# Weights of a two-layer block model, stored on the host in the order in which the kernel's transfers read them

**Trace summary.** The page is one execution under the profiler, slowest core; times in us unless marked ns, Lnnn a source line. Parts: engine busy times, 40 slices in busy tenths (PEclk is TensorE's granted clock), DMA queues, the critical chain, the costliest instruction groups (busy, mean ns, idle before and its releaser), DMA issues. The chain is left out here.

```text
span 3715.1 us, 29955 instructions
## 1 busy us (share of the span) xinstructions
PE 3076.0 (83%) x7692; PEld 1327.7 (36%) x7692; DVE 2225.1 (60%) x4968; ACT 1038.3 (28%) x3101; POOL 1271.7 (34%) x1104
## 2 busy tenths in 40 slices
PE   7989669889997787777777999978999777778776
PEld 2344334334443232232223444434444223223222
DVE  4320466656666676676664343865666677667667
ACT  1011341323333333333331100232333233333332
POOL 0000120444344445545540000243444444544553
PEclk8999779899999999999998999999999999999999
DMA  9921204999999999999995112799999999999998
GB/s 347 344 89 68 56 11 172 383 392 416 416 419 418 418 392 422 422 411 421 422 422 225 68 46 68 263 393 394 416 416 420 422 418 404 422 422 412 422 422 333
DMA packets 236867, 1229.91 MB, mean 331 GB/s; under 512 B 20065, under 2 KB 53601, under 8 KB 105116
## 3 DMA queue, kind: packets, MB, share of 16 engines
q0 software_dynamic: 147456, 1073.81, 70.1%
q1 hardware_dynamic: 86976, 150.65, 11.5%
q10 hardware_dynamic: 2332, 4.22, 0.3%
HBM read 1222.28 MB, written 6.32 MB: 331 GB/s over the span
## 5 line engine op out<-in xcount | busy, mean ns | idle before, releaser
L1437 PE MATMUL psum<-weight_ring,ctx_cols 128*128 128x512 f32 x2048 | 954.7, 610 | 235.2 <-ACT ctx_cols L1314 235.1
L1181 DVE CUSTOM_DVE_ANT_0 weight_ring<-weight_ring,xm_rows 128x1024 f32<-128x1024 f32 x512 | 625.3, 1226 | 359.0 <-DMA weight_ring<-in_peer_uv,current 323.1
L1138 POOL DMA_INDIRECT weight_ring<-in_peer_uv,current x480 | 570.3, 1188 | 682.7 <-PE psum L1437 618.4
L1437 PEld LDWEIGHTS psum<-weight_ring,ctx_cols 128*128 128x128 f32 x2048 | 376.9, 192 | 776.9 <-issue 388.3
L1437 PE MATMUL psum<-rows_ring,ctx_cols 128*128 128x512 f32 x1024 | 504.4, 616 | 107.8 <-ACT ctx_cols L1314 107.8
L1437 PE MATMUL psum<-mod_rows,ctx_cols 128*128 128x512 f32 x1024 | 505.1, 617 | 104.7 <-ACT ctx_cols L1314 104.6
L1306 ACT ACTIVATE dots<-dots 128x2 f32<-128x2 f32 x512 | 104.1, 203 | 1709.3 <-DVE dots L1181 1709.3
L1181 DVE CUSTOM_DVE_ANT_0 rows_ring<-rows_ring,xm_rows 128x1024 f32<-128x1024 f32 x256 | 314.6, 1229 | 232.7 <-DMA rows_ring<-in_peer_uv,current 209.2
L1181 DVE CUSTOM_DVE_ANT_0 mod_rows<-mod_rows,xm_rows 128x1024 f32<-128x1024 f32 x256 | 313.8, 1226 | 226.5 <-DMA mod_rows<-in_peer_uv,current 207.5
L1138 POOL DMA_INDIRECT rows_ring<-in_peer_uv,current x240 | 285.1, 1188 | 320.4 <-PE psum L1437 285.9
L1138 POOL DMA_INDIRECT mod_rows<-in_peer_uv,current x240 | 281.3, 1172 | 319.2 <-PE psum L1437 278.1
(11 more groups left out here) (218 smaller groups left out, 2740.9 us busy)
## 6 DMA issues: line engine op xcount, KB each, us to landing
wq<-in_peer_wq SPq DMA_DIRECT2D x32, 1024.0 KB, 25.1
weight_ring<-in_mod_w SPq DMA_DIRECT2D x12, 2048.0 KB, 14.5
front_ring<-in_mod_w SPq DMA_DIRECT2D x12, 2048.0 KB, 15.0
weight_ring<-in_hy_w_in SPq DMA_DIRECT2D x6, 2048.0 KB, 7.8
weight_ring<-in_ab_w_in SPq DMA_DIRECT2D x5, 2048.0 KB, 8.0
weight_ring<-in_peer_uv,current POOLq DMA_INDIRECT x480, 12.4
spectrum_saved<-cols ACTq DMA_DIRECT2D x16, 256.0 KB, 5.9
weight_ring<-in_ab_w_out SPq DMA_DIRECT2D x2, 2048.0 KB, 8.4
```

Source lines behind the costliest of these rows:

```text
L1138: pool.indirect_dma_start(out=ring[slot], out_offset=None, in_=table, in_offset=bass.IndirectOffsetOnAxis(ap=index, axis=0)).then_inc(m.ro ...
L1181: dve.tensor_tensor_reduce(out=u, in0=u, in1=m.xm[:, t, :], scale=1.0, scalar=0.0, op0=ALU.mult, op1=ALU.add, accum_out=dots[:, n % RING:n ...
L1437: mm = pe.matmul(m.psum[:, 2 * (t % 2) + half, :], diagonal[:, slot, :], v_part[slot][:, half * HALF:(half + 1) * HALF], start=False, stop ...
```

**Starting point.**

- median of 3 runs: 3721.3 us (3715.66 to 3722.86)
- the profiled execution: 3716.89 us, span 3715.1 us
- TensorE matmul / VectorE / ScalarE / GpSimd busy: 83% / 60% / 28% / 34% of the span
- HBM read, mean over the span: 1222.28 MB, 331 GB/s
- TensorE's wait ahead of the 384 matmuls of `hy_w_in`: 0.7 us
- TensorE's wait ahead of the 128 + 192 matmuls of `ab_w_in`: 0.7 us
- TensorE's wait ahead of the first 192 matmuls of `mod_w`: 16.6 us, for transfers of `mod_w`
- `mod_w`, 24 loads of 2 MB, median from issue to landing: 14.5 and 15.0 us (two rings)
- `wq`, 32 loads of 1 MB: 25.1 us
- `hy_w_in`, 6 loads of 2 MB: 7.8 us

**Task.**

```
mod = silu(c) @ mod_w[i] + mod_b[i]                 # mod_w[i]: 1024 x 6144
p   = h @ ab_w_in            (layer 0, 1024 x 2560)   y = mixed @ ab_w_out   (1024 x 1024)
z   = h @ hy_w_in + hy_b_in  (layer 1, 1024 x 3072)   y = conved @ hy_w_out  (1024 x 1024)

def peer(h, wq, keys, u_tab, v_tab):                # wq: 1024 x 2048
    q = (xt @ wq).reshape(n_tok, 8, 2, 128)
    s = einsum('nhpd,hpkd->nhpk', q, keys)          # then top 16 of 128, twice; top 16 of 256
    act = gelu(einsum('nd,nhkd->nhk', xb, u_tab[ib]))
    return einsum('nhk,nhkd->nd', gate * act, v_tab[ib])   # 128 experts for each token
```

**Patch.** The host stores `mod_w`, `ab_w_in`, `ab_w_out`, `hy_w_in`, `hy_w_out` and `peer_wq` in blocks of the shape [partition, k, column], so that a partition's part of a block is one contiguous piece: 16 KB for the blocks of 2 MB (pieces of 2 KB before) and 8 KB for a pair of `wq` (pieces of 1 KB before). In SBUF the tile `wq` changes from [P, KT, 512] to [P, 2, KT, 256], so each half is contiguous there too, and the matmuls take their operands from the new places. What is loaded, when, and what is computed stay.

```diff
 def load_query_weights(m, sp, a, layer, pair):
     half = pair % 2
-    sp.dma_start(m.wq[:, :, half * 2 * P:(half + 1) * 2 * P],
-                 feature_major(a["peer_wq"][layer])[:, :, pair * 2 * P:(pair + 1) * 2 * P]).then_inc(m.query_weights_landed[half], 16)
+    sp.dma_start(m.wq[:, half], a["peer_wq"][layer, pair]).then_inc(m.query_weights_landed[half], 16)
...
-def block_of(weights, n):
-
-    return weights[:, :, n * HALF:(n + 1) * HALF]
...
-def feature_major(weights):
-    return weights.rearrange("(k p) n -> p k n", p=P)
...
 def modulation_block(a, b):
-    weights = a["mod_w"][b // MOD_BLOCKS].rearrange("(p k) n -> p k n", k=KT)
-    return block_of(weights, b % MOD_BLOCKS)
+    return a["mod_w"][b // MOD_BLOCKS, b % MOD_BLOCKS]
...
-                    load_block(m, sp, PROJECT_FIRST + n, block_of(feature_major(a["ab_w_in"][0]), n))
+                    load_block(m, sp, PROJECT_FIRST + n, a["ab_w_in"][n])
...
-        m.wq = sb("wq", [P, KT, HALF])
+        m.wq = sb("wq", [P, 2, KT, 2 * P])
...
-                load_block(m, sp, HYENA_FIRST + n, block_of(weights, n))
+                load_block(m, sp, HYENA_FIRST + n, a["hy_w_in"][n])
...
-                mm = pe.matmul(m.psum[:, 6, :], m.cols[:, k, 0:P], m.wq[:, k, :], start=k == 0, stop=k == KT - 1)
+                mm = pe.matmul(m.psum[:, 6, :].rearrange("p (h n) -> p h n", h=2), m.cols[:, k, 0:P], m.wq[:, :, k, :],
+                               start=k == 0, stop=k == KT - 1)
...
-                mm = pe.matmul(m.psum[:, 4 + hp % 2, 0:3 * P], m.wq[:, k, hp % 4 * P:(hp % 4 + 1) * P], m.cols[:, k, P:SEQ],
+                mm = pe.matmul(m.psum[:, 4 + hp % 2, 0:3 * P], m.wq[:, hp // 2 % 2, k, hp % 2 * P:(hp % 2 + 1) * P], m.cols[:, k, P:SEQ],
...
+def column_blocks(weights, width):
+
+    return weights.reshape(KT, P, -1, width).transpose(2, 1, 0, 3)
...
+    for name in ("ab_w_in", "ab_w_out", "hy_w_in", "hy_w_out"):
+        arrays[name] = column_blocks(g[name][0], HALF)
+    arrays["peer_wq"] = np.stack([column_blocks(weights, 2 * P) for weights in g["peer_wq"]])
+    arrays["mod_w"] = g["mod_w"].reshape(2, P, KT, MOD_BLOCKS, HALF).transpose(0, 3, 1, 2, 4)
```

More of the change, by code:

```diff
@@ L506, in project @@
     blocks = 5
-    weights = feature_major(a["ab_w_in"][0])
     products = [(0, "q", f) for f in range(4)] + [(1, part, f) for f in range(4) for part in ("k", "kc")]
@@ L521, in _ @@
                 if n < blocks:
-                    load_block(m, sp, PROJECT_FIRST + n, block_of(weights, n))
+                    load_block(m, sp, PROJECT_FIRST + n, a["ab_w_in"][n])
                 else:
-                    load_block(m, sp, RESIDUAL_FIRST[0] + n - blocks, block_of(feature_major(a["ab_w_out"][0]), n - blocks))
+                    load_block(m, sp, RESIDUAL_FIRST[0] + n - blocks, a["ab_w_out"][n - blocks])
         @block.vector
@@ L1127, in _ @@
                 load_mod_row(m, sp, 0, 2)
-                load_block(m, sp, HYENA_FIRST, block_of(feature_major(a["hy_w_in"][0]), 0))
+                load_block(m, sp, HYENA_FIRST, a["hy_w_in"][0])
                 sp.wait_ge(m.v_used, TT * SLOTS)
-                load_block(m, sp, HYENA_FIRST + 1, block_of(feature_major(a["hy_w_in"][0]), 1))
+                load_block(m, sp, HYENA_FIRST + 1, a["hy_w_in"][1])
             if layer == 1:
@@ L1473, in hyena_project @@
     tiles = 3 * KT
-    weights = feature_major(a["hy_w_in"][0])
     with ExitStack() as scope:
@@ L1568, in _ @@
         def _(sp):
-            weights = feature_major(a["hy_w_out"][0])
-            load_block(m, sp, RESIDUAL_FIRST[1], block_of(weights, 0))
+            load_block(m, sp, RESIDUAL_FIRST[1], a["hy_w_out"][0])
             sp.dma_start(skip[:], a["hy_d_t"]).then_inc(m.inverse_landed, 16)
@@ L1575, in _ @@
             sp.wait_ge(m.v_spectrum_ready, 8)
-            load_block(m, sp, RESIDUAL_FIRST[1] + 1, block_of(weights, 1))
+            load_block(m, sp, RESIDUAL_FIRST[1] + 1, a["hy_w_out"][1])
         @block.tensor
@@ L1842, in constants @@
     }
-AS_THEY_COME = ("x", "c", "ctx", "c_ctx", "mod_w", "mod_b", "ln_g", "ln_b", "ab_w_in", "ab_w_out", "hy_w_in",
-                "hy_ffn_w1", "hy_ffn_w2", "hy_ffn_w3", "hy_w_out", "peer_wq")
+AS_THEY_COME = ("x", "c", "ctx", "c_ctx", "mod_b", "ln_g", "ln_b", "hy_ffn_w1", "hy_ffn_w2", "hy_ffn_w3")
+def column_blocks(weights, width):
+    return weights.reshape(KT, P, -1, width).transpose(2, 1, 0, 3)
 def laid_out(inputs):
```

**After the run.** Faster: a run takes 0.77% less time than it did.

The changed kernel takes 3687.04 us (median of 6 runs, 3686.08 to 3697.02), the kernel before 3717.26 us in the same comparison (6 runs): a ratio of 0.9923, with a 95% interval of 0.9912 to 0.9934, or 28.6 us less.

A forecast was written before the change was run, and what follows sets the result against it. The prediction took full DMA engines to bound the expert gather, almost two thirds of the span, and TensorE from 42 to 205 us. Gains of 4 + 6 + 9 = 19 us gave 3702 us, range 3682 to 3724.

The forecast's parts named there:

- both terms of the query weights: Query weight loads beside the expert gather, 6 us from cheaper bytes and 9 us from the first column products' shorter waits.
- the third term, the opening: Until 42 us, five blocks of 2.1 MB load faster in whole pieces: 4 us gained.
- Opening: Until 42 us, five 2.1 MB blocks at 412 instead of 353 GB/s gain 4.3 us, counted as 4.
- Bytes beside the gather: Sixteen 1.05 MB query weight loads, eight a layer, at 412 instead of 353 GB/s gain 6.8 us, counted as 6.
- Waits: First column product waits 23.9 us for weights, in two waits; larger pieces land sooner, and 9 us was counted.
- terms 2 and 3: Cheaper query weight bytes beside the gather, 6 us, and shorter waits of the first column products, 9 us.
- The way to the other side: Large weight pieces drain the gathered-row ring, stalling 2.5 us at sixteen loads, about 40 us, near 3742 us; slower given 0.10.

**Why the prediction was right.**

The main cause of the 28.6 us is the query weights: with their layout alone changed the kernel was 26 us faster (ratio 0.993, 0.9914 to 0.9947); with all the other blocks changed and the query weights left alone it was 2.6 us faster, and the interval includes zero (0.9993, 0.9983 to 1.0003). Two effects of the same pieces make up the 26 us. The weights come in time, so TensorE no longer stops for them: some 15 us. And their bytes take less time of DMA engines that are full with gather: 6 to 11 us. The direction held, and so did both terms of the query weights, with the waits counted too small and the bytes at the low end of what was measured; the third term, the opening, is not shown. The errors leave 9.6 us of the gain unforeseen.

The expert work from the opening of its first tile to the closing of its last, both layers together, gives the split in the traces: 2651.0 us before, 2625.9 us after, and 2626.3 us with the layout of the query weights alone. With all transfers as before and only the weights used later it took 2635.4 us, and with the change and the later use 2629.2 us.

- **Opening, forecast 4 us.** The run with all blocks but the query weights changed gained 2.6 us, anywhere from 6.3 us less to 1.1 us more. The loads of `mod_w` do land in 11.8 in place of 14.5 us, and the products of its second block start at 14.7 instead of 16.9 us. Little of that shows further on: the first expert tile opened at 643.45 instead of 645.96 us in the traces of the changed kernel and the one before, but at 647.67 us in that of the blocks alone. From 42 to 205 us TensorE was and is busy for over 150 of 163 us, so the quicker transfers there only lowered the DMA share from 0.91 to 0.85. That part of the argument held.
- **Bytes beside the gather, forecast 6 us.** The rate was about right: loads added where nobody waits for them cost 2.81 us a MB in 1 KB pieces and 2.37 us in 8 KB pieces (356 and 422 GB/s), where the forecast took 353 and 412 GB/s from the two queues' packets. The difference of 0.44 us a MB carries 0.2 either way. The count was too low: the gather starts at 622 us, while four of the eight row loads are still to come, so up to 12 loads a layer run beside it and not eight (two of them at 635 us, before the engines were full). 24 x 1.05 MB x 0.44 us = 11 us. The traces say less: with the later use in both, the expert work took 2635.4 - 2629.2 = 6.2 us less with large pieces.
- **Waits, forecast 9 us.** The forecast took the two waits of the column products, 23.9 us, and overlooked two more of 6.31 and 7.87 us ahead of row block 3 (the last quarter of the row products), which the trace names "issue" and not by the transfer. It then read terms 2 and 3 together from the shortfall of two stretches of 93 us, 17 us. In layer 0 that was the wrong stretch: from 650 to 743 us lies the wait ahead of row block 3, and that of the first column product ends at 790.8 us, in the next one, which fell short too. From 743 to 836 us, first before and then after:

```profile
743.00:836.00 93.00, 78.72 (x200) 37.04 (x199) 54.82 (x130) 27.57 (x90) 39.63 (x35) 0.93 0.98 392
```

```profile
743.00:836.00 93.00, 83.74 (x216) 38.76 (x215) 59.21 (x142) 29.91 (x99) 41.86 (x38) 0.98 1.01 421
```

A run that left all transfers as they were and only used the weights later, so that 38 us of waits shrank to 7, gained 13.4 us (8.6 to 17.9), and its expert work took 2651.0 - 2635.4 = 15.6 us less; the same edit on the changed kernel gained nothing (0.9927 against 0.9923). That 38 us of waiting were worth some 15 fits the forecast's reason: the gather went on while TensorE stood, until the ring was full, and caught up only what the DMA engines had room for.
- **The way to the other side**, bursts of large pieces that starve the gather, does occur, but at the four places in the expert work where two loads go out together and not at each of sixteen loads: after the change TensorE stands 4.25 and 4.55 us there in layer 0, 3.00 and 4.53 us in layer 1. The engines are full through it, 421 GB/s at a share of 1.01 in the stretch of the second of them, which fits the forecast's reason that bytes put off in a full queue are not lost. No run prices these stalls by themselves.

How the weights came to land in 9.2 us instead of 25.1 us is read from numbers, not tested by itself. Where two loads of 1.05 MB go out 0.4 us apart beside the gather, the second landed 21.0 us behind the first before the change (at 710.0 and 731.0 us) and 4.8 us behind it after (691.6 and 696.4 us). As an estimate from these times, at 417 GB/s the engines move 8.8 MB in 21.0 us, so a load got an eighth of them, near the ninth of a 1 KB piece that takes turns with an 8 KB gather packet; in 4.8 us at 421 GB/s they move 2.0 MB, so a load of 8 KB pieces got half. The Trainium skill (DMA: Bandwidth & Descriptors, section on queues, rings and completion order) says that each DMA engine goes round its queues packet by packet; the landing times agree with that if both queues send as many pieces in a turn.

That small pieces cost more time per byte stands in the Trainium skill as well (DMA: Bandwidth & Descriptors, Why small descriptors are slow): a fixed overhead of about 3 cycles a packet, on 32 bytes a cycle. As an estimate from that page alone, 1 KB takes 35 cycles and 8 KB 259, so 1 KB pieces cost (35 x 8) / 259 = 1.08 times as much; the runs show 2.81 / 2.37 = 1.19, with the gather beside them and some 0.1 either way. The direction agrees, the measured size is what the sum goes by.

What stays open: the split between waits and bytes carries the intervals of the runs, some 5 us each way. The pieces grew longer in HBM and in SBUF at once, and which end counts was not tried. Single executions of the changed kernel lie up to 11 us apart, and with the later use 16 us; two traced ones of these, 16.6 us apart, differ by 3.4 us in the expert work and by the rest ahead of it and between the layers, which no run here explains.

**What to carry to other kernels.**

When a stage is bound by full DMA engines, price every other transfer in it twice: by the DMA time of its bytes at its own piece size, and by how long it takes to land when its pieces take turns with larger packets. A layout on the host that makes a partition's part one piece mends both, but here it paid where the engines were full and somebody waited: the 34 MB of the query weights gained 26 us, all the other blocks together 2.6 us, which is not clear of zero. Look for waits at the instruction that reads the tile, not only under the name of the transfer: a wait can be labelled "issue".

**What the runs showed of the hardware.**

- Full DMA engines moved 417 to 422 GB/s from HBM in 8 KB packets, and 410 GB/s while a tenth of the bytes came in 1 KB pieces (356 GB/s for these by the added time), at busy shares of 1.01 and 1.02: the busy share does not show that the bytes got dearer, the GB/s beside it does.
- A load of 1.05 MB in 1 KB pieces landed 25.1 us after its issue (median of 32, most of them beside the gather), in 8 KB pieces 9.2 us, both from the same queue.
- A wait of TensorE's sequencer for a transfer was recorded as "issue" (6.31 and 7.87 us) in two of four cases; the product started 0.1 us after the load had landed in both.
